# Filter products behind the first half's product, and the first half's transposes behind two rows of x0

### Which function is being tuned?

```python
def reference(x, ...):                     # x: (8, 2048, 1024) float32
    h = rms_norm(x, g_norm)
    proj = h @ w_in + b_in                 # 8192 columns
    ...
    uc = centred_short_conv(hy_in, conv_w, conv_b)      # three taps along time
    x0, x1, v = uc[..., :Dh], uc[..., Dh:2*Dh], uc[..., 2*Dh:]
    k_fwd, k_bwd = implicit_filters(...)                # sine network @ w4, times exp(-t * deltas)
    v = bidir_long_conv(v * x1, k_fwd, k_bwd, hyena_d)  # by FFT, length 4096
    y_h = v * x0 * silu(hy_z)
    out_h = y_h @ w_hyena_out
    y_p = multiscale_pool_mixer(pl_in, ...) * silu(pl_z)
    out_p = y_p @ w_pool_out
    merged = gates[..., 0, :] * out_h + gates[..., 1, :] * out_p
    return rms_norm(x + merged @ w_out, g_final)
```

### What was edited?

The order of work changes in three places, and no instruction is added or taken away. TensorE issues two rows of `x0_proj` before the transposes of the first half instead of one; ScalarE brings two rows of x0 out of PSUM ahead of the first half's copies instead of one; VectorE makes the filter chunks 12 to 15 behind the first half's product instead of ahead of `u_conv(q, 0, 1)`. ScalarE's `negate` of chunks 8 to 15 keeps its place ahead of `u_evac(q, 1, 0)`.

```diff
@@ pe_program
                 u_proj(q, 1, 0)
                 u_proj(q, 1, 1)
-                x0_proj(q, 0, range(1))
+                x0_proj(q, 0, range(2))
                 u_transpose(q, 0)
-                x0_proj(q, 0, range(1, 4))
+                x0_proj(q, 0, range(2, 4))
                 u_transpose(q, 1)
@@ act_program
                 u_evac(q, 1, 0)
                 u_center(q, 1, 0)
                 u_last(q)
-                x_evac(q, 0, range(1))
+                x_evac(q, 0, range(2))
                 u_copy(q, 0)
-                x_evac(q, 0, range(1, 4))
+                x_evac(q, 0, range(2, 4))
                 u_copy(q, 1)
@@ dve_program
                 u_conv(q, 0, 0)
-                for ch in range(8, 16):
+                for ch in range(8, 12):
                     filter_evac(q, ch)
                 u_conv(q, 0, 1)
                 u_product(q, 0)
+                for ch in range(12, 16):
+                    filter_evac(q, ch)
                 u_conv(q, 1, 0)
                 u_last(q)
```

### What does the profiler show before the change?

How to read it: one execution, slowest core, us unless ns; L and a number is a source line. 1 busy time by engine, 2 the same in 40 slices (tenths; PEclk the granted TensorE clock), 3 DMA queues, 4 the chain that set the end, 5 groups by cost and what they waited for, 6 DMA issues and landing times.

```text
span 988.1 us, 15754 instructions; the slowest of 8 cores (984.5 to 988.1 us)
## 1 busy us (share of the span) xinstructions
PE 936.5 (95%) x5628; PEld 540.7 (55%) x5628; DVE 674.6 (68%) x827; ACT 428.8 (43%) x645; POOL 68.8 (7%) x107
## 2 busy tenths in 40 slices
PE   4399999999999999999999999998999999999996
PEld 1364687544578744468754457873444444444442
DVE  3868699978779997869997877999222121122476
ACT  4967534427733535853442774252112212111243
POOL 1000000000000000000000000001000002333200
PEclk9689999999999999999999999999999999999999
DMA  9942210673311186221067212118972235041297
GB/s 276 214 106 40 67 43 23 192 156 88 50 64 44 56 208 158 42 66 44 22 191 157 90 28 65 43 51 224 229 200 43 43 49 122 1 66 20 71 283 244
DMA packets 34624, 103.28 MB, mean 105 GB/s; under 512 B 3246, under 2 KB 6062, under 8 KB 32499
## 3 DMA queue, kind: packets, MB, share of 16 engines
q1 hardware_dynamic: 21651, 78.67, 25.9%
q0 software_dynamic: 12896, 23.60, 16.4%
HBM read 109.06 MB, written 15.73 MB: 126 GB/s over the span
## 4 chain that ended last, share of the span: by engine, by line
PE 82%; DVE 6%; issue 5%; ACT 3%; DMA 2%; DVEq 0%; ACTq 0%; SPq 0%
PE ps L491 79%; DMA out<-s_PW 2%; DVE s_AR L1328 1%; ACT s_AR L997 1%; PE ps L503 1%; DVE s_AR L1318 1%; PE ps L581 1%; DMA s_PW<-zT 1%; PE ps L716 1%; PE ps L515 1%; DVE s_AR L1344 1%; ACT s_AR L884 0%; DVE s_AR L1473 0%; PE ps L722 0%; ACT s_AR L899 0%
## 5 line engine op out<-in xcount | busy, mean ns | idle before, releaser
L491 PE MATMUL ps<-s_AR 128*128 128x256 bf16 (+1 forms) x2304 | 349.2, 309 | 3.4 <-DVE s_AR L1473 2.5
L491 PEld LDWEIGHTS ps<-s_AR 128*128 128x128 bf16 x2304 | 225.1, 98 | 115.7 <-issue 8.0
L491 PE MATMUL ps<-s_HT,s_AR 128*128 128x512 bf16 (+1 forms) x1056 | 233.9, 374 | 1.1 <-DVE s_AR L1522 1.1
L491 PE MATMUL ps<-s_HT,s_PW 128*128 128x512 bf16 x768 | 170.3, 379 | 0.0
L491 PEld LDWEIGHTS ps<-s_HT,s_AR 128*128 128x128 bf16 x1056 | 103.7, 98 | 119.9 <-issue 2.0
L491 PEld LDWEIGHTS ps<-s_HT,s_PW 128*128 128x128 bf16 x768 | 75.0, 98 | 85.4
L1328 DVE SCALAR_TENSOR_TENSOR s_AR<-s_AR,s_par 128x1536 f32<-128x1536 f32 x80 | 99.1, 1281 | 24.9 <-ACT s_AR L1028 13.7
L1530 DVE TENSOR_TENSOR s_AR<-ps,s_AR 128x512 bf16<-128x512 f32 x32 | 22.1, 692 | 89.6 <-PE ps L491 89.6
L1537 DVE TENSOR_TENSOR s_AR<-ps,s_AR 128x512 f32<-128x512 f32 x32 | 22.1, 691 | 88.4 <-PE ps L491 88.4
L1172 ACT ACTIVATE s_AR<-ps,s_par 128x512 f32<-128x512 f32 x32 | 22.0, 688 | 88.6 <-DVE s_AR L1537 78.2
L491 PE MATMUL ps<-s_PW,s_AR 128*128 128x512 bf16 x256 | 59.8, 379 | 0.0
(11 more groups left out here) (126 smaller groups left out, 1018.6 us busy)
## 6 DMA issues: line engine op xcount, KB each, us to landing
s_AR<-ftab SPq DMA_DIRECT2D x32, 512.0 KB, 3.4
s_AR<-itab SPq DMA_DIRECT2D x16, 1024.0 KB, 8.9
s_AR<-x_tiles SPq DMA_DIRECT2D x16, 512.0 KB, 13.7
s_PW<-x SPq DMA_DIRECT2D x16, 512.0 KB, 7.9
out<-s_PW SPq DMA_DIRECT2D x15, 512.0 KB, 6.9
s_PW<-w_in POOLq DMA_DIRECT2D x12, 512.0 KB, 9.7
s_AR<-w_in POOLq DMA_DIRECT2D x8, 512.0 KB, 15.5
yhs<-s_AR SPq DMA_DIRECT2D x4, 1024.0 KB, 6.4
```

The source lines that it names most:

```text
L491: last = e.matmul(out, lhsT=l, rhs=r, start=(start and i == 0), stop=(stop and i == len(pairs) - 1))
```

### What were the times without the change?

| what | before |
|---|---|
| time, median of 3 runs | 987.44 us (986.91 to 988.02) |
| profiled execution: its own time; span of the slowest core | 989.65 us; 988.1 us |
| spans of the eight cores | 984.5 to 988.1 us |
| TensorE (PE) busy | 936.5 us, 95% |
| VectorE (DVE) busy | 674.6 us, 68% |
| ScalarE (ACT) busy | 428.8 us, 43% |
| GpSimd (POOL) busy | 68.8 us, 7% |
| mean granted TensorE clock, core 0 | 0.982 |
| chain that ended last, by engine | PE 82%, DVE 6%, issue 5%, ACT 3%, DMA 2% |

### What was expected?

TensorE was taken to bound the kernel, waiting at each front stage's end for the VectorE and ScalarE chain. Four quarters at 3.1 us added 12.4 to 987.4, giving 999.8 us, range 995.5 to 1003.5.

### Did it help?

Run time went up by 1.5%.

| what | before | after |
|---|---|---|
| time, median | 987.82 us | 1002.99 us |
| ratio, 95% interval | | 1.0152 (1.0142 to 1.0162) |
| profiled execution: own time; span of the slowest core | 989.65; 988.1 us | 1001.33; 999.8 us |
| TensorE's waits in the four front stages | 6.3 us | 14.3 us |

What follows compares the result with a forecast made beforehand.

Steps and rivals of the forecast that it cites:

- The first half's product ends 2.6 us earlier: On VectorE, outer taps starting after four filter chunks instead of eight end this product near 244.9 instead of 247.5.
- The eight negations end near 248.1 us of the second quarter's trace, the four x1 rows near 250.8, and the centre tap moves by 3.1 us: On ScalarE, the last four negations wait for the moved chunks, delaying row evictions and the centre tap by about 3.1 us.
- TensorE stalls for 2.9 us ahead of the v rows: After 32 of 64 matmuls, v rows need PSUM banks that ScalarE empties only from about 248.8: near 2.9 us.
- TensorE's idle time: At the last transposes, 1.08 us idle before; claimed that TensorE then has none left to absorb the shift.
- The two rows of x0 only fill time elsewhere: On TensorE, the two x0 rows ahead of the transposes were claimed only to fill time elsewhere; no size given.
- Four quarters cost 4 x 3.1 = 12.4 us: Whole kernel: the centre tap's shift of about 3.1 us is paid in each quarter, 12.4 us in all.
- The strongest way to the other side: If late negations held up nothing, the 1.08 us wait ends each quarter: 4.3 us saved, 983.1 us; chance of faster 0.05.

Runs made afterwards that it cites:

- the second timing: Changed kernel with the negations of chunks 12 to 15 behind the four x1 rows, ahead of the centre tap, timed again: 996.72 us, 1.0079 to the kernel before.

### Why was the prediction right, and the term that it missed?

The forecast was 999.8 us (995.5 to 1003.5), slower; measured were 1002.99 us against 987.82, near the upper end of the range. The main cause is as forecast. ScalarE makes negated copies of filter chunks (`negate`), and those of chunks 12 to 15 stand in its list ahead of the second half's x1 rows, the projections that it brings out of PSUM; the change makes these chunks 7.5 us later, and all that stands behind the copies waits. The centre tap of the second half comes 2.5 to 2.9 us later in each quarter. The front stage, counted from the first x1 product of the second half to the product behind the last transposes, is as much longer, 11.3 us in four quarters.

This is shown. Moving those four negations behind the second half's evictions, with all else of the change kept, gave 985.63 us, by the ratio 0.37% or 3.7 us faster than the kernel before, which took 989.15 us beside it. Moving the chunks alone, without the new order of x0, gave 1003.87 us, a ratio of 1.0149 against 1.0152 for the whole. And the front stage follows the centre tap: in the second quarter the change moved the one by 2.88 us and the other by 2.92; with the four negations between the x1 rows and the centre tap it was 1.12 and 1.12; with them behind the evictions, 0.70 and 0.68 the other way.

Step by step:

- *The first half's product ends 2.6 us earlier.* It does, by 2.6 us.
- *The eight negations end near 248.1 us of the second quarter's trace, the four x1 rows near 250.8, and the centre tap moves by 3.1 us.* It moved by 2.88 us. The negations ended 9.1 us behind the start of the x1 products, against 9.2 forecast; the four evictions, taken at 0.69 us each, took 2.40 us together instead of 2.76: one behind the other without a wait, they overlap a little in the trace.
- *TensorE stalls for 2.9 us ahead of the v rows.* It did: 2.79 us in the second quarter, 11.3 us in all four. But the stall stands ahead of a wait that is there anyway: with the four negations behind the x1 rows and ahead of the centre tap, the stall was gone and the kernel still 0.79% slower than before. TensorE's idle time was not used up either, as the forecast had it: in quarters in which its clock stayed up, it still waited 0.4 and 1.1 us at the last transposes. Nothing absorbed the shift because the last product row sets their end.
- *The two rows of x0 only fill time elsewhere.* With that part of the change alone the front stages were as long as before, and the time 0.14% longer (0.04 to 0.24).
- *Four quarters cost 4 x 3.1 = 12.4 us.* This step failed in two sizes, which in part cancel: that the time came within 3.2 us of the forecast owes something to luck. The front stages gave 11.3 us. And a term was missing: behind the stall the granted TensorE clock falls, which by the estimate below makes about 2.4 us of the 3.9 that are left of the 15.2.

The missing term, on core 7, second and third quarter of the changed kernel side by side. The table by stretches (window and its us; busy us of TensorE, its weight loads, VectorE, ScalarE, GpSimd; granted TensorE clock; DMA share and GB/s), then TensorE's timeline of either quarter:

```profile
252.00:255.00 3.00, 2.86 (x7) 1.02 (x8) 0.00 (x0) 2.85 (x4) 0.00 (x0) 0.51 0.00 0
...
416.80:420.00 3.20, 3.09 (x15) 1.46 (x16) 0.00 (x0) 3.05 (x4) 0.00 (x0) 1.00 0.00 0
```

```profile
252.14 8.43 PE L491 MATMUL ps<-s_HT,s_AR 128*128 128x512 bf16 x32 [2.78 <-ACT s_AR L970]
...
279.70 5.40 PE L491 MATMUL ps<-s_AR 128*128 128x256 bf16 x48 [0.94 <-DVE s_AR L1411]
```

```profile
416.91 7.07 PE L491 MATMUL ps<-s_HT,s_AR 128*128 128x512 bf16 x32 [2.78 <-ACT s_AR L970]
...
434.06 0.38 PE L581 MATMUL ps<-s_ident,s_AR 128*128 128x128 bf16 x4 [1.07 <-ACT s_AR L1007]
...
443.74 5.40 PE L491 MATMUL ps<-s_AR 128*128 128x256 bf16 x48 [0.17 <-issue]
```

The same stall of 2.78 us stands ahead of both. Behind the first the clock was 0.51 for 3 us (the lower level of 1.2 GHz), and 32 products took 8.43 us; behind the second it stayed at 1.00, and they took 7.07. The 1.4 us more do not lengthen the front stage, since TensorE would wait for the last product row anyway. But the last transposes then come almost in one block, and ScalarE's four copies in one; x0's centre tap behind them is 0.7 us later, and the sine products wait 0.94 us: they start 27.56 us behind the end of the stall in the one quarter, 26.83 in the other, 0.73 us apart. The clock fell in 20 of the 32 quarters of the eight cores. So the term is some 0.7 to 1.1 us in such a quarter and by estimate 2.4 us in a program (2.5 such quarters of four on average).

The two terms make 13.7 us. The mean span of a core, over the executions that the ratios count, is 13.4 us longer: 985.8 us in the kernel before (14 executions beside the experiments, as the spans of those beside the change are not on record) and 999.25 in the change (six). Of what is left of the 15.2, 1.3 us are the difference between the two timings of the kernel before, 987.82 us beside the change and 989.15 beside the experiments; its cause stays open. The two traces show only 11.7 us, as work that the change does not touch differs too: the x1 products of the first quarter start 1.0 us earlier in the changed kernel, and waits of TensorE for the next quarter's weights, up to 1.3 us on some cores before and up to 0.9 after, move from core to core.

The Trainium skill (TensorE: Matmul & The Clock Gate, Part 1) says that the array gets 1.2 or 2.4 GHz by how busy it has lately been. The trace agrees on the two levels: 0.51 behind the one stall, 1.00 behind the other.

The strongest way to the other side was told rightly in its sign and nearly in its size, but not in its mechanism: were the late negations to hold up nothing, the wait of 1.08 us ahead of the last transposes would end in each quarter and the time be 983.1 us. With them out of the way the kernel was 3.7 us faster than before, against 4.3 forecast. But of that wait 0.98 us remained. The chain behind the centre tap moved forward by 0.7 to 1.1 us, and what TensorE lost instead is mainly its wait ahead of the first half's transposes, 2.0 us in four quarters.

### What carries over to other kernels?

When work on one engine is moved later, list every reader of its result, and in each reader's queue what stands behind it: here the readers of the moved chunks that mattered were four copies of 0.53 us with no hurry of their own, which blocked some 10 us of urgent work behind them (the x1 rows, the centre tap and the v rows). Move the unhurried readers along with the work, and the same move that cost 1.5% gains 0.4%. Price a new stall of the matrix engine not by its length alone but also by the products behind it at the lower clock.

### What did the runs show of the hardware that had not been expected?

How often TensorE's granted clock fell behind idle time can be counted over eight cores and four quarters, 32 in all. In the kernel before, the single idle piece of 1.08 us ahead of the last transposes left it at 1.00 over the 5 us around and behind it in all 32. With the new order of x0 alone, two pieces stand there, of 0.4 to 0.8 and 1.1 us; it fell in one of 32. With the late negations between the x1 rows and the centre tap there are three, of 0.52, 0.88 and 1.08 us within 4 us and with four short transposes between them; it fell in 17 of 32 (to 0.62 over the next 4 us in one of them) and in 18 in the second timing. So the pieces need not be one. The change's single stall of 2.92 us in the first quarter lowered it on all eight cores, and that of 2.78 us in the others in 12 of 24, on the same core in one quarter and not in the next.

What the lower clock cost depended on the waits behind it. Where TensorE had to wait for the last product row anyway, the products' 1.4 us more left the front stage as long as it was and cost 0.7 us in the stage behind it. Where only a wait of 0.2 us was left, 1.2 of 1.6 us stayed.
